# The inverse of a triangular matrix: 8x8 blocks by substitution in VectorE lanes instead of three doubling levels

## The edit

The 8x8 diagonal blocks of the inverse are made by forward substitution in VectorE, and the doubling levels start at l = 3. GpSimd masks the blocks (`bm`), VectorE gathers each row's eight entries and spreads them (`bx`), one TensorE product with a block matrix of ones lays each block's entries into all of its lanes, ScalarE copies them out of PSUM (`bs`), and VectorE substitutes (`bi`) and transposes. The products Y1, X1, Y2, X2, the steps z0 and xt and two level masks go. The triangular mask of the decay is folded into the differences: `upper` becomes 0 or -1e30, and the four operations take a minimum with it; the multiplication `dm` goes. ORDER is laid out anew up to `vk`.

```diff
         zi, zf = head("inv_t", [P, HW]), head("inv_t_full", [P, T])
+        blk, blk_rhs = head("blocks", [P, NT * B8]), head("blocks_spread", [P, NT * B8, B8])
+        lanes = head("block_rows", [P, NT, B8 // 2, 3, 1 + B8])
+        lane_prod = head("block_products", [P, NT, B8 // 2, 1 + B8])
+        lane_x = head("block_inverse", [P, NT, 1 + B8])
         th = [bdt, adt, bdt, adt]
...
-        ORDER = """fvt s0.0 dif s0.1 colb fr bd s0.2 eg fk s0.3 kk th3 s0.4 S0 s0.5 z0 s0.6 xt sl3 E0 s0.7 dm qk s1.0 Y1
-                   e0 s1.1 tv P0 s1.2 vp s1.3 s1.4 X1 kpd T0 S1 s1.5 E1 s1.6 Y2 qd P1 s1.7 O0 s2.0 X2 e1 T1 S2 s2.1
-                   E2 cv0.0 s2.2 Y3 O1 s2.3 cv0.1 P2 X3 s2.4 cv0.2 s2.5 Y4 T2 s2.6 S3 cv0.3 s2.7 X4 E3 s3.0 e2 O2 s3.1 Y5
-                   th0 P3 s3.2 cv1.0 s3.3 X5 T3 cv1.1 s3.4 sl0 s3.5 Y6 O3 cv1.2 s3.6 tq s3.7 X6 cv1.3 s4.0 e3 s4.1 vk
-                   th1 s4.2 s4.3 r0 sl1 s4.4 r1 tfq s4.5 v1 cv2.0 s4.6 s4.7 r2 tk s5.0 v2 e4 s5.1 cv2.1 s5.2 r3 tfk
-                   s5.3 v3 cv2.2 s5.4 osq cv2.3 s5.5 s5.6 s5.7 on th2 s6.0 e5 s6.1 ot sl2 s6.2 oa s6.3 cola s6.4 colh
+        ORDER = """fvt s0.0 dif s0.1 colb fr bd s0.2 eg fk s0.3 kk th3 s0.4 S0 s0.5 bm s0.6 bx E0 s0.7 P0 s1.0 e0
+                   s1.1 bs tv T0 bi s1.2 s1.3 S1 s1.4 vp E1 s1.5 s1.6 kpd s1.7 P1 s2.0 Y3 s2.1 s2.2 X3 O0 e1 s2.3
+                   T1 S2 s2.4 Y4 E2 qd s2.5 O1 P2 s2.6 X4 sl3 s2.7 qk S3 s3.0 Y5 cv0.0 E3 s3.1 T2 cv0.1 s3.2
+                   X5 O2 e2 P3 s3.3 cv0.2 s3.4 cv0.3 T3 s3.5 Y6 th0 cv1.0 s3.6 O3 sl0 s3.7 X6 cv1.1 s4.0 tq e3 cv1.2
+                   s4.1 vk cv1.3 s4.2 th1 s4.3 r0 sl1 s4.4 r1 tfq s4.5 v1 cv2.0 s4.6 s4.7 r2 tk s5.0 v2 e4 s5.1 cv2.1 s5.2
+                   r3 tfk s5.3 v3 cv2.2 s5.4 osq cv2.3 s5.5 s5.6 s5.7 on th2 s6.0 e5 s6.1 ot sl2 s6.2 oa s6.3 cola s6.4 colh
                    s6.5 s6.6 s6.7 e6""".split()
...
 
+                def blocks_spread():
+                    pe.wait_ge(sem("blk"), 2 * c + 2)
+                    pe.matmul(bA[:, 0:NT * B8 * B8], same_block[:], blk_rhs[:].rearrange("p a b -> p (a b)"),
+                              start=True, stop=True).then_inc(sem("blk_ps"), 1)
+
                 def level_y(l):
                     if l < LEVELS - 1:
-                        pe.wait_ge(sem("atm"), 6 * c + l + 1)
-                    if l == 1:
-                        pe.wait_ge(sem("x0"), c + 1)
-                    else:
-                        pe.wait_ge(sem("x_new"), 5 * c + l - 1)
+                        pe.wait_ge(sem("atm"), 3 * c + l - L8 + 1)
+                    pe.wait_ge(sem("x_new"), 4 * c + l - L8 + 1)
                     if l < LEVELS - 1:
                         quads(bA, atm[l % 2], xi).then_inc(sem("y_ps"), 1)
                         return
...
 
+                def blocks_spread():
+                    act.wait_ge(sem("blk_ps"), c + 1)
+                    act.copy(lanes[:, :, :, 0:2, 1:].rearrange("p n m r k -> p (n m) r k"),
+                             bA[:, 0:NT * B8 * B8].rearrange("p (m r k) -> p m r k", r=2, k=B8)).then_inc(sem("blk_rows"), 1)
+
                 def level_y(l):
-                    act.wait_ge(sem("y_ps"), 6 * c + l)
+                    act.wait_ge(sem("y_ps"), 4 * c + l - L8 + 1)
                     rows_ = slice(0, P) if l < LEVELS - 1 else slice(HB, P)
                     act.copy(yi[rows_, :], bA[rows_, 0:HW]).then_inc(sem("y"), 1)
 
...
                 def gates2():
                     dve.wait_ge(sem("setup_ps"), 3)
+
+                    step(dve.tensor_scalar(upper[:], upper[:], -1.0, 1e30, ALU.add, ALU.mult))
                     step(dve.tensor_copy(table[:, :, Q_GCUM, :],
                                          bB[:, 0:HEADS * NT].rearrange("p (h n) -> p h n", n=NT)))
...
                     dve.wait_ge(sem("setup_act"), 5)
-                    dve.wait_ge(sem("ld_head"), 64)
+                    dve.wait_ge(sem("ld_head"), 80)
+                    dve.memset(lane_x[:, :, 0:1], 1.0)
+                    unit = level_mask[:, LEVELS - 1, 0:B8].unsqueeze(1).to_broadcast([P, NT, B8])
+                    step(dve.tensor_copy(lanes[:, :, :, 0:2, 0], unit.rearrange("p n (m r) -> p n m r", r=2)))
 
...
                         q = slice(n * P, (n + 1) * P)
-                        ins = dve.tensor_scalar(dt_[:, q], g_line[:, q], h_small[:, Q_GCUM, n:n + 1], 0.0, ALU.subtract,
-                                                ALU.min)
+                        ins = dve.scalar_tensor_tensor(out=dt_[:, q], in0=g_line[:, q], scalar=h_small[:, Q_GCUM, n:n + 1],
+                                                       in1=upper[:], op0=ALU.subtract, op1=ALU.min)
                     ins.then_inc(sem("dif"), 1)
...
-                def dm():
-                    step(dve.tensor_tensor(c4(dt_[:]), c4(dt_[:]), over_tiles(upper[:]), ALU.mult))
 
                 def qd():
                     dve.wait_ge(sem("eg"), c + 1)
...
 
-                def z0():
-                    dve.wait_ge(sem("atm"), 6 * c + 1)
-                    dve.tensor_tensor(c4(zi[:]), half_tiles(level_mask[:, LEVELS - 1, :]), c4(atm[0]), ALU.subtract)\
-                        .then_inc(sem("z0"), 1)
-
-                def xt():
-                    dve.wait_ge(sem("z0"), c + 1)
-                    dve.transpose(xi, zi[:]).then_inc(sem("x0"), 1)
+                def blocks_gather():
+                    dve.wait_ge(sem("blk_masked"), c + 1)
+                    dve.tensor_reduce(blk[:].rearrange("p (n i) -> p n i", n=NT),
+                                      atm[0].rearrange("p (n b i) -> p n i b", n=NT, i=B8), AX.X, ALU.add)\
+                        .then_inc(sem("blk"), 1)
+                    dve.wait_ge(sem("blk"), 2 * c + 1)
+                    dve.tensor_tensor(blk_rhs[:], blk[:].unsqueeze(2).to_broadcast([P, NT * B8, B8]),
+                                      level_mask[:, 1, 0:B8].unsqueeze(1).to_broadcast([P, NT * B8, B8]), ALU.mult)\
+                        .then_inc(sem("blk"), 1)
+
+                def blocks_inverse():
+
+                    dve.wait_ge(sem("blk_rows"), c + 1)
+                    factor = lanes[:].rearrange("p n m r k -> p n (m r k)")[:, :, 2 + B8:12 * (1 + B8):3 * (1 + B8) + 2]
+                    step(dve.tensor_tensor(lane_prod[:], lanes[:, :, :, 0, :],
+                                           factor.unsqueeze(3).to_broadcast([P, NT, B8 // 2, 1 + B8]), ALU.mult))
+                    step(dve.tensor_tensor(lanes[:, :, :, 2, :], lanes[:, :, :, 1, :], lane_prod[:], ALU.add))
+                    step(dve.tensor_copy(lane_x[:, :, 1:3], lanes[:, :, 0, 0:3:2, 0]))
+                    for m in range(1, B8 // 2):
+                        w = 2 * m + 1
+                        step(dve.tensor_tensor(lane_prod[:, :, 0:2, 0:w], lanes[:, :, m, 0:3:2, 0:w],
+                                               lane_x[:, :, 0:w].unsqueeze(2).to_broadcast([P, NT, 2, w]), ALU.mult))
+                        step(dve.tensor_reduce(lane_x[:, :, w:w + 2], lane_prod[:, :, 0:2, 0:w], AX.X, ALU.add))
+                    dve.tensor_tensor(zi[:].rearrange("p (n b i) -> p n b i", n=NT, i=B8),
+                                      lane_x[:, :, 1:].unsqueeze(2).to_broadcast([P, NT, HB // B8, B8]),
+                                      half_tiles(level_mask[:, 2, :]).rearrange("p n (b i) -> p n b i", i=B8), ALU.mult)\
+                        .then_inc(sem("z_new"), 1)
+                    dve.wait_ge(sem("z_new"), 5 * c + 1)
+                    dve.transpose(xi, zi[:]).then_inc(sem("x_new"), 1)
 
                 def level_x(l):
-                    dve.wait_ge(sem("zy_ps"), 6 * c + l)
+                    dve.wait_ge(sem("zy_ps"), 4 * c + l - L8 + 1)
                     if l < LEVELS - 2:
                         dve.tensor_tensor(zi[:], zi[:], bC[:, 0:HW], ALU.subtract).then_inc(sem("z_new"), 1)
-                        dve.wait_ge(sem("z_new"), 6 * c + l)
+                        dve.wait_ge(sem("z_new"), 5 * c + l - L8 + 2)
...
                 def level(l):
-                    if l == 0:
-                        pool.wait_ge(sem("masked"), c + 1)
-                    elif l == 2:
-                        pool.wait_ge(sem("z0"), c + 1)
-                    elif l > 2:
-                        pool.wait_ge(sem("y_ps"), 6 * c + l - 2)
+                    if l == L8 + 1:
+                        pool.wait_ge(sem("blk"), 2 * c + 1)
+                    elif l > L8 + 1:
+                        pool.wait_ge(sem("y_ps"), 4 * c + l - L8 - 1)
                     pool.tensor_tensor(c4(atm[l % 2]), c4(a_c), half_tiles(level_mask[:, l, :]), ALU.mult)\
                         .then_inc(sem("atm"), 1)
+
+                def blocks_mask():
+                    pool.wait_ge(sem("masked"), c + 1)
+                    pool.tensor_tensor(c4(atm[0]), c4(a_c), half_tiles(level_mask[:, 0, :]), ALU.mult)\
+                        .then_inc(sem("blk_masked"), 1)
+                    level(L8)
 
...
```

(40 more changed lines are left out.)

## What the kernel has to compute

```python
decay = jnp.where(tri_incl, jnp.exp(jnp.where(tri_incl, diff, 0.0)), 0.0)
kk = jnp.einsum('bhncd,bhnsd->bhncs', k, k)
a_mat = jnp.where(tri_strict, beta[..., None] * kk * decay, 0.0)
rhs = jnp.concatenate([v * beta[..., None], k * (beta * jnp.exp(G))[..., None]], axis=-1)
sol = lax.linalg.triangular_solve(a_mat + eye, rhs, left_side=True, lower=True, unit_diagonal=True)
value, k_cum = sol[..., :dv], sol[..., dv:]
attn_intra = jnp.einsum('bhncd,bhnsd->bhncs', q, k) * decay
```

## Where the time went without the edit

| what | before |
|---|---|
| time, median of 3 (lowest, highest) | 1998.96 us (1997.97, 2000.25) |
| profiled execution: its own time, its span | 2000.39 us, 1998.6 us |
| busy, share of the span: TensorE, VectorE, ScalarE, GpSimd | 98%, 45%, 34%, 47% |
| chain that ended last | TensorE 92%, VectorE 4%, issue 1%, ScalarE 1% |
| 240 to 320 us: busy TensorE, VectorE, ScalarE, GpSimd | 79.50, 52.07, 31.59, 30.92 us |
| granted TensorE clock, 240 to 320 us | 1.00 of full speed |
| VectorE, differences of one head (L2007), four of 128x128, in all | 0.87 us |
| VectorE, one operation of 128x4; of 128x256 from PSUM | 0.16 us; 0.42 us |
| VectorE, transpose of 128x256 (L2067) | 0.45 us |

### Its profile

One profiled execution on the slowest core, in us unless ns is written; L12 is line 12 of the kernel. 1 busy time (PEld: TensorE's weight loads), 2 busy tenths in 40 slices (PEclk: granted clock), 3 DMA queues, 4 the chain that ended last, 5 costly groups with the idle time before them and its releaser, 6 DMA issues.

```text
span 1998.6 us, 28274 instructions
## 1 busy us (share of the span) xinstructions
PE 1957.3 (98%) x10421; PEld 1599.6 (80%) x10421; DVE 906.6 (45%) x1567; ACT 688.2 (34%) x1383; POOL 931.4 (47%) x711
## 2 busy tenths in 40 slices
PE   7899999999999999999999999999999999999997
PEld 5787778777788888888888888888788888888886
DVE  4766776677652222121212366576532234235143
ACT  4343333433342223332324344545332332222122
POOL 3443444435434456445445633234244565546455
PEclk9999999999999999999999999999999999999999
DMA  5122112211223343333233322112132323323232
GB/s 191 54 85 73 61 34 83 84 63 54 72 64 95 121 157 94 106 94 96 94 95 95 126 85 74 52 63 65 62 137 90 108 83 98 106 85 103 88 104 74
DMA packets 52902, 178.50 MB, mean 89 GB/s; under 512 B 6688, under 2 KB 7520, under 8 KB 52576
## 3 DMA queue, kind: packets, MB, share of 16 engines
q1 hardware_dynamic: 52336, 174.88, 27.3%
q10 hardware_dynamic: 496, 2.65, 0.4%
HBM read 173.29 MB, written 4.23 MB: 89 GB/s over the span
## 4 chain that ended last, share of the span: by engine, by line
PE 92%; DVE 4%; issue 1%; ACT 1%; DMA 0%; POOL 0%; DVEq 0%; POOLq 0%; ACTq 0%; SPq 0%
PE bank L286 27%; PE bank L288 26%; PE bank L287 26%; PE bank L1527 2%; PE bank L1516 2%; PE bank L1510 2%; PE bank L986 1%; PE bank L1703 1%; PE bank L1690 1%; PE bank L970 1%; PE bank L956 1%; DVE decay_b L2013 0%; PE bank L930 0%; ACT slab_hi L268 0%; DMA residual<-x_t 0%
## 5 line engine op out<-in xcount | busy, mean ns | idle before, releaser
L275 POOL TENSOR_TENSOR slab_lo<-slab_raw,slab_hi 128x512 fp32r<-128x512 f32 x604 | 824.6, 1390 | 969.3 <-ACT slab_hi L268 969.2
L286 PE MATMUL bank<-u_hi,slab_hi 128*128 128x512 f32 x1584 | 657.6, 415 | 14.3 <-POOL slab_lo L275 13.6
L288 PE MATMUL bank<-u_hi,slab_lo 128*128 128x512 f32 x1584 | 621.2, 392 | 0.0
L287 PE MATMUL bank<-u_lo,slab_hi 128*128 128x512 f32 x1584 | 619.7, 391 | 0.0
L268 ACT CAST slab_hi<-slab_raw 128x1024 fp32r<-128x1024 f32 x302 | 313.9, 1045 | 219.6 <-PE bank L288 218.5
L286 PEld LDWEIGHTS bank<-u_hi,slab_hi 128*128 128x128 f32 x1584 | 299.2, 189 | 74.8 <-issue 18.7
L288 PEld LDWEIGHTS bank<-u_hi,slab_lo 128*128 128x128 f32 x1584 | 298.4, 188 | 64.8
L287 PEld LDWEIGHTS bank<-u_lo,slab_hi 128*128 128x128 f32 x1584 | 299.7, 189 | 53.6 <-issue 1.9
L286 PE MATMUL bank<-hidden_hi,slab_hi 128*128 128x512 f32 x432 | 168.4, 390 | 0.3
L287 PE MATMUL bank<-hidden_lo,slab_hi 128*128 128x512 f32 x432 | 168.1, 389 | 0.0
L288 PE MATMUL bank<-hidden_hi,slab_lo 128*128 128x512 f32 x432 | 168.1, 389 | 0.0
(11 more groups left out here) (340 smaller groups left out, 2626.3 us busy)
## 6 DMA issues: line engine op xcount, KB each, us to landing
slab_raw<-slabs SPq DMA_DIRECT2D x302, 512.0 KB, 3.5
g_and_cum_rows<-row_store SPq DMA_DIRECT2D x7, 512.0 KB, 6.4
residual<-x_t SPq DMA_DIRECT2D x2, 1024.0 KB, 7.1
x_tok<-x SPq DMA_DIRECT2D x1, 2048.0 KB, 12.4
residual<-x_t SPq DMA_DIRECT2D x1, 2048.0 KB, 8.9
residual_store<-residual SPq DMA_DIRECT2D x1, 2048.0 KB, 10.2
residual<-residual_store ACTq DMA_DIRECT2D x1, 2048.0 KB, 9.1
out_t<-residual SPq DMA_DIRECT2D x8, 256.0 KB, 2.0
```

What stands on the lines that cost most here:

```text
L275: ins = pool.tensor_tensor(w_lo[s][:, ks, :], raw[s][:, ks, :], w_hi[s][:, ks, :].bitcast(F32), ALU.subtract)
L286: pe.matmul(bank, w_hi[s][:, k, :], x_hi[:, k, :], start=first, stop=False)
L287: pe.matmul(bank, w_hi[s][:, k, :], x_lo[:, k, :], start=False, stop=False)
L288: mm = pe.matmul(bank, w_lo[s][:, k, :], x_hi[:, k, :], start=False, stop=last)
```

## Forecast, written ahead of the run

The prediction took TensorE to bound the head rounds and summed 1999 - 24.4 (products removed) + 3.4 (product added) + 2.4 (longer differences) + 1.6 (closer turns) = 1982 us, range 1974 to 1993.

## Measured

The kernel needs nearly the same time, 0.39% less.

| what | before | after |
|---|---|---|
| time, median (lowest, highest), 5 runs each | 2000.25 us (1997.97, 2001.91) | 1992.02 us (1990.43, 1992.23) |
| ratio, 95% interval | | 0.9961 [0.995, 0.9972] |
| profiled execution: its own time, its span | 2000.39, 1998.6 us | 1992.13, 1990.2 us |
| busy TensorE, VectorE, whole span | 1957.3, 906.6 us | 1937.8, 926.7 us |
| TensorE's waits for VectorE's `decay_b`, all heads | 2.4 us, 7 times | 12.7 us, 8 times |

What follows compares the result with a forecast made beforehand.

Steps and rivals of the forecast that it cites:

- TensorE bounds the head rounds: Head rounds: TensorE is busy 79.50 of 80 us, so work taken off it shortens the time unless a new wait arises.
- one level's group: Removed products Y1, X1, Y2, X2 on TensorE: 0.82 us for one group, about 3.05 us a head, 24.4 us for eight.
- the spread product: One 128x128 by 128x256 product added on TensorE in each head: 0.43 us, 3.4 us in all.
- the four differences: In front of the exponential, on a chain TensorE waits for: each 0.07 us longer, 0.3 us a head, 2.4 us.
- the closer turns: T0 soon after scaling P0, spread product soon after the gather: perhaps 0.2 us more a head, 1.6 us.
- the substitution: Some ten short VectorE operations, 3.5 us, with 4.8 us of slab parts before Y3: it should just fit.
- the strongest way to the other side: VectorE ends the substitution late, logits, Y3 and X3 slip, TensorE waits 3.5 us a head instead of 0.5: 2006 us.

## Afterwards

### Why the kernel gained 8 us and not 17

The main cause is a collision of VectorE with GpSimd. The four differences in front of the decay's exponential grew from 0.87 to 1.13 us when the mask was folded into them. That moved the last three operations on four columns, which stand between them and the product `decay_b`, past the start of GpSimd's split of a weight slab. Two of the three then took 1.31 and 1.24 us instead of 0.17 and 0.16, each ending with one half of the split. TensorE, which waits for `decay_b` before it forms K times K transposed (`kk`), waited 1.76 us instead of 0.35 in each of seven heads, 9.9 us in all. It is shown from four sides. With the fold taken back alone the changed kernel took 1983.2 us instead of 1992.0; the wait was 0.33 us again in six of the seven heads, and stayed at 1.91 in the first, where the differences waited 0.47 us for the load of their rows and so brought the same collision without the fold. With the fold put alone into the kernel before, the time rose from 1999.5 to 2008.1 us. With the fold kept and only GpSimd's split held back until the column operations were done, it took 1983.8 us. With the fold kept and the three column operations moved behind `decay_b`, it took 1985.2 us.

The Trainium skill, "SBUF — State Buffer", section "Who interferes with whom", says that VectorE and GpSimd share a pair of SBUF ports as an exclusive lock: a VectorE instruction in a two-port mode, which `tensor_scalar` can enter, blocks fully when GpSimd was first, and one with two SBUF inputs contends with a GpSimd instruction that reads SBUF, as the split does. The traces agree: the held ones are `tensor_scalar` on SBUF (1.31 for 0.17 us) and `tensor_tensor` with both inputs in SBUF (1.30 for 0.69 us), while a product with one input in PSUM, which the same section has free of the lock, took 0.73 us in the middle of a split.

Point by point:

- That TensorE bounds the head rounds, and that work taken off it shortens the time: right. With the fold taken out, the blocks and the new order together gave 16.3 us against the kernel before (1999.5 less 1983.2); the two were never run apart.
- That one level's group costs 0.82 us, four of them 3.05 us a head, and the spread product 0.43: right. A group and the spread product read 0.81 (1.27 less 0.46) and 0.44 in the changed kernel.
- That the four differences cost 0.3 us a head at a chain TensorE waits for: this is the step that failed. Their own growth was sized well, 0.28 estimated and 0.26 measured, but the way it was to cost time was wrong. The exponential behind the differences was not delayed, as ScalarE was still at a cast (it starts 1.26 us behind their start before and after). What grew was the wait for `decay_b`, by 1.41 us a head, because the column operations behind the differences were carried into the split. Over seven heads that is 9.9 us, where the term had 2.4. The profile before had the warning: `decay_b` took 1.30 us there, and the split began 0.11 us behind the start of the last column operation. The prediction read TensorE's wait of 0.35 us and did not ask what GpSimd did beside the chain.
- That the closer turns cost 0.2 us a head, at the transpose T0 behind the scaling P0 and at the spread product: the places were wrong, and the size less than half. T0 and the spread product hardly wait. The last transpose of probabilities, T3, waits 0.34 us for its scaling, and X3 waits 0.31 us where it had 0.15; together 0.5 us a head more.
- That the substitution takes 3.5 us in VectorE and fits before Y3: it took 4.7 us (274.08 to 278.79), as one of its eleven operations, a sum of two SBUF operands, was itself stretched to 1.28 us beside a split. It fitted, but by luck as much as by reckoning: the room was 5.2 us and not 4.8, and it ended 0.5 us ahead of Y3 (279.32).
- That the strongest way to the other side is a substitution that ends late: it did not happen. The danger sat 10 us earlier in the round, in operations that the change had not touched.

The sum for a looped round: 64.63 before, less 3.05, plus 0.44, plus 1.41 at `kk`, plus 0.34 at T3, plus 0.16 at X3, gives 63.93 us; measured is 64.10, and 0.17 us stays open. The seven looped rounds thus give under 4 us in all (3.6 in the profiled executions). The rest of the 8 us comes from ahead of the first `kk` (2.5 us) and from behind the last (2.3 us). In the round ahead of the first head, TensorE's waits ahead of the transposes of that head's `cq` and `raw_fq` fell from 3.12 and 2.41 to 1.69 and 0.73 us, with one new wait of 0.44 for `ck`. This comes of the blocks and the new order and not of the fold: with the fold alone the wait for `cq` was still 3.11 us, and with the fold taken back it was 1.69. Which of the moved tokens does it was not tried apart. The granted clock between 50 and 70 us was also higher, 0.91 of full speed instead of 0.83. About 0.7 us of the 2.5 is no gain of the change: the products for the gates, which stand earlier, already began at 22.63 instead of 23.36 us, and over the traces of all six kernels this point lies anywhere from 21.67 to 23.36. Against all this stands the wait at the first `kk`, 1.4 us longer. The last round has no split beside `kk` and so none of the loss.

### What to carry to other kernels

Before lengthening anything on a chain that another engine waits for, lay the timelines of VectorE and GpSimd side by side and look at how far each short operation is from the start of the next GpSimd operation; a margin of 0.1 us is no margin. A VectorE operation whose time is several times that of its like, with nothing in its wait column, was in these traces being held, by the operation that ran on GpSimd at that time. Fewer or shorter VectorE operations are worth nothing by their count where one of them moves into such a stretch; holding back a GpSimd operation that has slack can be the cure: here it gave 1983.8 us, within 1 us of taking the fold back (1983.2).

### What the runs showed of the hardware

- The time that a held operation loses goes by when it is issued, not by its size. One on 128x4 elements that came 0.01 us behind the start of the split took 1.31 us instead of 0.17; one on 128x512 that came 0.07 us behind it took 1.78 instead of 0.69; both lose 1.1 us. The same 128x512 one that came 0.55 us behind it (before the change) took 1.30, a loss of 0.6.
- Between two GpSimd operations that follow each other at once, VectorE gets in for a moment: the middle one of the three column operations took 0.16 us at 265.60, as the first half of the split ended, and the next was held by the second half.
- The exclusion goes both ways: the two halves of a split took 2.52 us together where short operations slipped between them, and 2.97 to 2.99 where `decay_b`, 0.69 us long when free, took its turn there.
- After one of the waits of 1.76 us the next `kk` took 1.85 us instead of 1.16 in the profile of the changed kernel, and that round lasted 65.31 instead of 64.10 us. TensorE's granted clock, 1.00 up to that wait, was 0.66 of full speed between 202 and 204 us and 0.50, 1.2 GHz, between 204 and 206, and from 208 us it was 1.00 again, 2.4 GHz. The fold alone on the kernel before had the same waits and six equal rounds of 66.07 us between its seven waits, so the waits do not always bring it.
